# Adding the squares of the residuals on GpSimd ahead of the ones-matrix product

### What is the reference?

```python
merged = sigmoid(g_a) * y_a + sigmoid(g_b) * y_b
x = x + gate_m * (merged @ w_out)                      # residual 1
h2 = rms_norm(x, g_norm_ffn) * (1 + scale_f) + shift_f # needs mean(x*x) over 1024 channels
ff = (silu(h2 @ w_ffn_gate) * (h2 @ w_ffn_up)) @ w_ffn_down
x = x + gate_f * ff                                    # residual 2
return rms_norm(x, g_final)                            # needs mean(x*x) again
```

### What does the change do?

For each of the eight sums, GpSimd adds the squares of chunks 0 to 6 in six steps into an f32 tile (tt[0] or tt[1]); the sixth step writes the total as bf16 in the place of chunk 0. TensorE then multiplies the ones matrix with that total and with chunk 7 only. The adds stand between GpSimd's weight loads, ahead of a load if the square's chunk comes no later in the program's order than the product that frees the load's slot. The first tanh of the second half waits for the last add that uses its tile. In the last two down chunks, the sums stand at products 14 and 18 instead of 10 and 10.

```diff
+        if name == "lw":
+            self.freed_at[n] = len(self.order)
+
+    def pool_order(self):
+        at = 0
+        adds = [(i, ("add",) + x) for i, x in enumerate(self.order) if x[0] in ("wo", "d") and 0 < x[2] < 7]
+        for n, label in enumerate(self.loads):
+            at = max(at, self.freed_at[n - NP] if n >= NP else 0)
+            while adds and adds[0][0] < at:
+                self.pool.append(adds.pop(0)[1])
+            self.pool.append(label)
+        self.pool += [x for _, x in adds]
...
+    ADD = {label[1:]: ("pa", i + 1) for i, label in enumerate(x for x in T.pool if x[0] == "add")}
...
@@ gpsimd
-            for label in T.loads:
+            for label in T.pool:
                 kind, c = label[0], label[2]
-                if kind in ("ga", "gb"):
+                if kind == "add":
+                    _, src, g, c = label
+                    held = actT if src == "wo" else m2T
+                    total = tt[g % 2]
+                    if c == 1:
+                        need(SQ[(src, g, 0)])
+                    else:
+                        need(ADD[(src, g, c - 1)])
+                    need(SQ[(src, g, c)])
+                    e.tensor_tensor(out=held[:, 0, hcol(g)] if c == 6 else total, in0=held[:, 0, hcol(g)] if c == 1 else total,
+                                    in1=held[:, c, hcol(g)], op=ALU.add).then_inc(s["pa"], 1)
+                elif kind in ("ga", "gb"):
...
@@ tensor, sums(label, lo, hi)
                 for c in range(lo, hi):
-                    need(SQ[(src, g, c)])
-                    m = e.matmul(bank(b), ones[:, :], held[:, c, hcol(g)], start=(c == 0), stop=(c == 7))
-                if hi == 8:
+                    need(SQ[(src, g, 7)] if c else ADD[(src, g, 6)])
+                    m = e.matmul(bank(b), ones[:, :], held[:, 7 * c, hcol(g)], start=(c == 0), stop=(c == 1))
+                if hi == 2:
                     m.then_inc(full, 1)
...
-                        sums(("st1", g + 1), 0, 8)
+                        sums(("st1", g + 1), 0, 2)
...
-                        sums(label, 0, 8)
+                        sums(label, 0, 2)
                     elif g == NG - 1:
-                        sums(label, 7, 8)
+                        sums(label, 1, 2)
...
-                        if label == ("d", NG - 1, 6) and k == 10:
-                            sums(("st2", NG - 2), 0, 8)
-                        if label == ("d", NG - 1, 7) and k == 10:
-                            sums(("st2", NG - 1), 0, 7)
+                        if label == ("d", NG - 1, 6) and k == 14:
+                            sums(("st2", NG - 2), 0, 2)
+                        if label == ("d", NG - 1, 7) and k == 18:
+                            sums(("st2", NG - 1), 0, 1)
...
@@ scalar
+                    if label == ("ga", 2, 0):
+                        need(ADD[("d", 1, 6)])
                     tanh(label, "fr%d" % T.bank[label][0])
```

More of the change, by code:

```diff
@@ L62, in __init__ @@
         self.latest = {}
+        self.pool = []
+        self.freed_at = {}
         self.front = []
@@ L497, in plan @@
             mark("fx", NG - 1, c, 1)
+    t.pool_order()
     return t
@@ L644, in build_nc @@
                 "dg", "cst", "cvr", "zsub", "zmul", "zm", "zt", "zsl", "zsd", "m2", "hv",
-                "S", "exp", "pv", "rc", "ao", "tg", "mt", "wdm", "fx", "fy", "xg", "rsp", "oe"])
+                "S", "exp", "pv", "rc", "ao", "tg", "mt", "wdm", "fx", "fy", "xg", "rsp", "oe", "pa"])
     with contextlib.ExitStack() as stack:
@@ L738, in _, with need @@
         def _(e):
+            def need(event):
+                e.wait_ge(s[event[0]], event[1])
             def load(label, src):
```

### Where does the old version spend its time?

The page is one execution under the profiler, slowest core; times in us unless marked ns, Lnnn a source line. Parts: engine busy times, 40 slices in busy tenths (PEclk is TensorE's granted clock), DMA queues, the critical chain, the costliest instruction groups (busy, mean ns, idle before and its releaser), DMA issues.

```text
span 1189.0 us, 17479 instructions; the slowest of 8 cores (1180.3 to 1189.0 us)
## 1 busy us (share of the span) xinstructions
PE 1111.4 (93%) x5308; PEld 480.4 (40%) x5308; DVE 582.2 (49%) x723; ACT 537.9 (45%) x709; POOL 177.2 (15%) x331
## 2 busy tenths in 40 slices
PE   1498899899999999999989999999999999999996
PEld 0243344333443333444434444444444434444442
DVE  5617864698856555535454343111744543433113
ACT  1546475899999999322641111113222621111112
POOL 1115410000110000321111111111111111111101
PEclk9999999999999999999999999999999989999998
DMA  9984130001433221997435455455993445545523
GB/s 170 179 210 89 27 61 9 10 18 18 66 49 66 36 36 27 149 190 131 72 56 86 72 75 76 67 76 94 203 214 66 72 71 80 79 72 73 72 35 141
DMA packets 69317, 100.98 MB, mean 85 GB/s; under 512 B 20976, under 2 KB 28656, under 8 KB 69232
## 3 DMA queue, kind: packets, MB, share of 16 engines
q0 software_dynamic: 41024, 68.99, 37.9%
q1 hardware_dynamic: 27776, 30.10, 9.6%
q10 hardware_dynamic: 432, 0.79, 0.2%
HBM read 153.21 MB, written 8.39 MB: 136 GB/s over the span
## 4 chain that ended last, share of the span: by engine, by line
PE 86%; ACT 5%; issue 2%; DVE 2%; DMA 2%; SPq 1%; POOLq 0%; ACTq 0%; POOL 0%; DVEq 0%
PE psb L1043 24%; PE psb L817 20%; PE psb L1056 13%; PE psb L945 9%; PE psb L963 8%; PE psb L880 5%; PE psb L924 3%; DMA U<-x_t 2%; ACT U L1152 2%; PE psb L974 1%; ACT xha L1152 1%; PE psb L850 1%; PE psb L991 1%; DVE hT L1287 1%; PE psb L822 1%
## 5 line engine op out<-in xcount | busy, mean ns | idle before, releaser
L1152 ACT ACTIVATE U<-psb 128x1024 bf16<-128x1024 f32 x171 | 169.6, 1021 | 10.2 <-PE psb L945 9.3
L945 PE MATMUL psb<-U,KV 128*128 128x512 bf16 x512 | 151.6, 377 | 8.0 <-ACT xha L1152 4.0
L1088 ACT ACTIVATE tt<-psb 128x512 f32<-128x512 f32 x93 | 55.3, 597 | 212.6 <-PE psb L1043 119.5
L1403 DVE RECIPROCAL tt<-psb 64x512 f32<-64x512 f32 x32 | 107.4, 3355 | 76.9 <-PE psb L963 76.5
L1043 PE MATMUL psb<-U,KV 128*128 128x512 bf16 x640 | 141.8, 383 | 0.0
L1425 DVE SCALAR_TENSOR_TENSOR U<-psb,small,U 128x512 f32<-128x512 f32 x64 | 48.0, 750 | 152.3 <-PE psb L1056 125.8
L963 PE MATMUL psb<-U,KV 128*128 128x512 bf16 x342 | 101.5, 378 | 0.4 <-ACT U L1152 0.4
L1043 PE MATMUL psb<-U,wr 128*128 128x512 bf16 x432 | 96.4, 384 | 2.9 <-DVE tt L1445 2.9
L1043 PEld LDWEIGHTS psb<-U,KV 128*128 128x128 bf16 x640 | 63.4, 99 | 77.9 <-issue 4.2
L1152 ACT ACTIVATE xha<-psb 128x1024 bf16<-128x1024 f32 x85 | 86.7, 1020 | 4.0 <-PE psb L945 3.8
L1088 ACT ACTIVATE wq<-psb 128x512 f32<-128x512 f32 x50 | 29.8, 597 | 116.3 <-PE psb L1043 77.3
(11 more groups left out here) (191 smaller groups left out, 1467.4 us busy)
## 6 DMA issues: line engine op xcount, KB each, us to landing
KV<-w_gu_c POOLq DMA_DIRECT2D x44, 256.0 KB, 4.6
U<-x_t SPq DMA_DIRECT2D x32, 256.0 KB, 5.8
wr<-w_ada_c POOLq DMA_DIRECT2D x32, 256.0 KB, 5.8
U<-x_t SPq DMA_DIRECT2D x16, 512.0 KB, 17.1
out<-U SPq DMA_DIRECT2D x29, 256.0 KB, 3.7
wr<-w_gu_c POOLq DMA_DIRECT2D x28, 256.0 KB, 4.7
KV<-w_ada_c POOLq DMA_DIRECT2D x4, 1024.0 KB, 30.7
KV<-w_gate_c POOLq DMA_DIRECT2D x16, 256.0 KB, 6.8
```

Source lines behind the costliest of these rows:

```text
L945: m = e.matmul(bank(2 * (N % 2) + i), kT[:, hd, kt * 128:(kt + 1) * 128], qT[:, hd, :], start=True, stop=True)
L1088: e.activation(out=tiles[i], in_=bank(T.bank[label][0]), func=AF.Tanh, scale=0.5).then_inc(s[sem], 1)
L1152: e.activation(out=pT[N % NPT], in_=PSB[N % 2][:, :], func=AF.Exp, scale=ATTN_SCALE).then_inc(s["exp"], 1)
L1403: e.reciprocal(out=rec[o, :], in_=b[dn, lo:lo + 512]).then_inc(s["rc"], 1)
```

### How fast was the old version?

| | |
|---|---|
| time, median of 3 runs | 1191.01 us (1189.46 to 1259.74) |
| profiled execution: own time / span | 1190.58 us / 1189.0 us |
| spans of the cores | 1180.3 to 1189.0 us |
| TensorE (PE) busy | 1111.4 us (93%) |
| VectorE (DVE) busy | 582.2 us (49%) |
| ScalarE (ACT) busy | 537.9 us (45%) |
| GpSimd (POOL) busy | 177.2 us (15%) |
| chain that ended last | PE 86%, ACT 5%, issue 2%, DVE 2%, DMA 2% |

### Faster or slower?

The kernel now needs 0.65% less time.

The changed kernel takes 1182.72 us (median of 5 runs, lowest 1182.52), the kernel before 1191.01 us (median of 5). The ratio is 0.9935, 95% interval 0.9916 to 0.9955: 5.4 to 10.0 us less. The forecast was 1182.3 us. In some executions the cores of one die ran at a lower granted clock (0.83 to 0.95) and took 50 to 180 us longer; the ratios leave these out, and where they shift a median, it is given without them too, as "undisturbed".

What follows compares the result with a forecast made beforehand. TensorE was taken to bound the kernel where the change acts, busy except for one short wait per half. Seven sums at 1.30 us less 0.3 us at the end gave 8.8 us, so 1182.3 us, range 1179.5 to 1187.5.

Steps and rivals of the forecast that it cites:

- A sum gives back 1.30 us: Each of eight ones-matrix sums on TensorE loses six of eight products of 0.217 us, 10.4 us for all eight.
- the short wait moves forward with it: TensorE's wait behind each half's second normalization counts from the sum's end, so a shorter sum shortens that chain too.
- The adds are hidden: GpSimd's 48 adds of 1.26 us between load issues make TensorE wait not at all or a few tenths.
- backlog: Second w_out group: add plus issue about 1.95 us against 1.73 us per chunk, some 1.5 us over six adds.
- The load issues slid: GpSimd's weight loads come some 3 us later, hidden because they are issued many chunks ahead.
- The end gives 1.3 us back and loses 0.3 us: Final multiplies (5.38 us) start about 0.4 us later; the last update waits for VectorE: 0.3 us lost, not 1.3 gained.

### Why was the prediction right, and where a term was off?

The main cause is the one that was forecast: TensorE bounds the work from 480 us on, which runs in two halves of two groups of tokens, and it got 48 matmuls less there. With only these put back, and the adds kept, the kernel took 1191.94 us against 1182.72 us for the changed kernel and 1191.01 us before. Its ratio to the kernel before was 1.0002 (0.9992 to 1.0011), that of the changed kernel 0.9935: a difference of 8.0 us, where the change itself brought 7.7 us by the same measure.

Step by step, on cores that lost no clock, in us from the first matmul of the first half to the last residual update. The waits are the one in each half in which TensorE stands idle behind the second normalization:

| stretch | before | after | less | forecast |
|---|---|---|---|---|
| to the wait of the first half | 129.35 | 127.07 | 2.28 | 2.6 |
| from there to the wait of the second half | 348.42 | 343.59 | 4.83 | 5.2 |
| from there to the last residual update | 219.34 | 219.11 | 0.23 | 1.0 |
| sum | 697.11 | 689.77 | 7.34 | 8.8 |

("After" is taken from a kernel with 13 more products ahead of each wait, whose results are overwritten, since the changed kernel lost clock on all cores; the filling does not move the end of the wait, which is 0.51 us instead of 3.31 us long.)

- **A sum gives back 1.30 us, and the short wait moves forward with it.** Right in the main: 7.1 us of the 7.8 us forecast for the first two stretches. Of the 0.7 us that is missing, 0.4 us is lost directly behind the first sum of each half, where TensorE now stands 0.14 and 0.24 us and did not before. With the adds left out it stands there as long, so they are not the cause; what it waits for was not found. The other 0.3 us is the wait itself, 3.31 and 3.03 us long instead of 3.15 and 2.92 us. Without adds it was 3.14 and 2.92 us, so this part is theirs: they lengthen the first normalization on VectorE, ScalarE is still at work on it, and the second normalization starts 0.45 us behind its sum instead of 0.26 us.
- **The adds are hidden.** Right: 1.15 to 1.20 us each, apart from the first of a row beside a busy VectorE (up to 1.62 us), against 1.26 us forecast. An add and a load issue took 1.73 us together and not 1.95 us, so no backlog built up, and the last add was done 1.2 us ahead of the sum that needs it. With the products put back, the first 478 us of the late work took exactly what they took before. The load issues slid by 2.3 us in the w_out group and by up to 5.3 us in the down product, more than the 3 us forecast, and still made nobody wait.
- **The end gives 1.3 us back and loses 0.3 us.** This step was mis-sized. The order of events was right: the norm comes later, VectorE's eight multiplies start 0.43 us later against the update ahead of them (0.4 us forecast), run past the end of TensorE's products, and the last update waits for them. But the multiplies were put at their old 5.38 us, and took 6.29 us, because the last group's sixth add runs on GpSimd at the same time (from 1160.59 us, 1.20 us long). Without adds they took 5.39 us. So the end lost 1.07 us and not 0.3 us, and the last two sums together gave 0.2 us where 1.0 us was expected. (By the forecast's own terms, 0.4 us later less a wait of 0.2 us that is used up, the loss would have been 0.2 us.)
- **What stands behind the last update was put at nothing.** ScalarE's last instruction came 4.45 us behind it instead of 4.25 us: TensorE's wait ahead of the very last ones-matrix product grew from 1.73 to 4.07 us, the clock had fallen when it ran, and it took 0.59 us instead of 0.38 us. That leaves 7.1 us from the schedule.
- **The clock was not in the forecast.** TensorE idles 3.3 and 3.0 us in the two waits of the changed kernel, and behind each of them its granted clock was about half for some 3 us, on all eight cores: 2.9 to 3.3 us in all. In the one profile of before this happened behind 6 of 16 waits, and the slowest core was the one that lost most, 4.6 us. Over 21 executions that evens out: filling the waits gave the slowest core 2.7 us before the change and 2.9 us after it, so the clock takes about the same from both.

The forecast's 8.8 us and the measured 8.3 us lie closer together than their parts do. The schedule shows 7.1 us and not 8.8 us. The slowest core gained 8.5 us, and the mean of the cores 8.1 us, between the two kernels with filled waits; the 1.0 to 1.4 us above the schedule's 7.1 us are not explained. Ahead of the stretches of the table the profiled cores lie 4 to 5 us apart, and these runs do not separate what comes from there. So that the time came within 0.5 us of the forecast is in part luck.

That GpSimd's adds hold up VectorE only where it reads two SBUF tiles (858 against 681 ns for the normalizing product, 751 in both for the update out of PSUM) is also how the Trainium skill, "SBUF — State Buffer", section "Who interferes with whom", has it: an instruction of VectorE with two SBUF inputs gets its second one through a read port shared with GpSimd. The traces agree, and show how the two share it: in the changed kernel, on all eight cores, whichever started first kept its own length (within 0.05 us) and the other was stretched. A normalizing product that started 0.09 us behind an add took 1.64 us instead of 0.68 us and ended 0.55 us behind that add; an add that started 0.08 us behind a normalizing product took 1.62 us instead of 1.15 us.

### What carries over to other kernels?

Where TensorE has work from end to end, a sum over chunks that it makes with a ones matrix can go to an idle GpSimd at most of its worth (0.217 us per product here, against 1.15 us per add that nobody waits for; 7.1 of 9.1 us came out), if the last add has slack ahead of the product that needs it. Check what VectorE does beside those adds: an operation on two SBUF tiles that starts while an add runs gets longer by most of what is left of that add, and near the end of the kernel that is on the path. And look at the clock behind every wait of TensorE of some 3 us: filling the two waits was worth 2.6 us of the time here, a third of what the change itself brought.

### What did the runs show of the hardware that was not expected?

- A wait of TensorE of 2.9 to 3.3 us was followed by a granted clock of about half for some 3 us in 16 of 16 cases in the changed kernel (3.31 and 3.03 us). With waits of 3.14 to 3.16 and 2.92 us it was so in 6 of 16 cases in the kernel before, in 13 of 16 with the products put back, and in 15 of 16 without the adds. So the length alone does not decide it; what does was not found. With the waits cut to 0.1 to 0.5 us by 13 products whose result is overwritten it never was, in 32 cases.
- One GpSimd add of 1.20 us beside VectorE multiplies with two SBUF tiles lengthened them by 0.91 us in all, and a single one of the eight took all of it (1.64 us instead of 0.75 us). An add beside updates that read PSUM took 1.16 us and the updates the same 0.75 us as without it.
